# Differential attention: the fourth group's values projected beside its own heads, its norms in single columns

### Which function is being tuned?

```python
def diff_attention(h, w_qkv, w_o, lq1, lk1, lq2, lk2, subln_g, lambda_init):
    qkv = h @ w_qkv
    q, k, v = jnp.split(qkv, 3, axis=-1)
    ...
        s = jnp.einsum('bqhmd,bshmd->bhmqs', qblk, k).astype(jnp.float32) * scale
        s = s - slopes[None, :, None, None, None] * dist.astype(jnp.float32)
        s = jnp.where(dist >= 0, s, NEG_INF)
        p = jax.nn.softmax(s, axis=-1)
        a = p[:, :, 0] - lam * p[:, :, 1]
        return jnp.einsum('bhqs,bshe->bqhe', a.astype(v.dtype), v)
    ...
    o = rmsnorm(o, subln_g) * (1.0 - lambda_init)
    return o.reshape(B, S, DIFF_HEADS * DIFF_V_DIM) @ w_o
```

### What does the change do?

Four things change. (1) In groups two and three the pv of head 3 is issued behind the first key unit instead of ahead of the key block; ScalarE's and VectorE's order follows (head 3's copy and square behind one more unit; the last output block is added to h ahead of one `lo_unit`). The loops over these groups become plain Python loops on TensorE, ScalarE and VectorE; SyncE's stays. (2) The four value units of group four are no longer projected in group three's key and value block (TensorE returns after the keys), but among group four's heads, into PA instead of PD; the wait for the values moves from the first transposition to the first pv. The scores follow the value units 0 and 2, and output unit 0. (3) A half's norm: the sums are four matmuls with one column of ones as the moving operand, so they give a column per head and token block; mean, root and reciprocal work on these four columns (`hcol`), and four transpositions of the broadcast columns put them back in PC, from where the product reads them. Sums and transpositions stand inside output units 2 and 3. (4) In `diff_scores` the two halves' first matmuls come first, then the two second ones, and the last four units' parts begin with unit 1.

```diff
-                for m in range(2):
-                    half = slice(64 * m, 64 * m + 64)
-                    dst = PC[:, 512 * m:512 * m + 384]
-                    pe.matmul(dst[:, 0:P], q_sb[half, j, Q0], k_sb[half, j, 0:P], start=True, stop=True)
-                    ins = pe.matmul(dst[:, P:3 * P], q_sb[half, j, Q1], k_sb[half, j, :], start=True, stop=True)
+                halves = [slice(64 * m, 64 * m + 64) for m in range(2)]
+                for m, half in enumerate(halves):
+                    pe.matmul(PC[:, 512 * m:512 * m + P], q_sb[half, j, Q0], k_sb[half, j, 0:P],
+                              start=True, stop=True)
+                for m, half in enumerate(halves):
+                    ins = pe.matmul(PC[:, 512 * m + P:512 * m + 3 * P], q_sb[half, j, Q1], k_sb[half, j, :],
+                                    start=True, stop=True)
...
-                    if kq == 0 and behind:
-                        diff_turn(g, 3)
-                        diff_pv(g, 2)
-                    if kq == 1:
+                    if kq == 0:
                         if behind:
+                            diff_turn(g, 3)
+                            diff_pv(g, 2)
+                        else:
                             diff_pv(g, 3)
-                        else:
-                            head_norm_sums(g)
...
+                if g == 2:
+                    return
...
+            def half_norm_sums(i):
+
+                pe.wait_ge(dif["o_sq"], GROUPS + i)
+                for c in range(4):
+                    ins = pe.matmul(PC[:, 512 * i + c:512 * i + c + 1],
+                                    k_flat[:, 512 * i + c * P:512 * i + (c + 1) * P], ones[:, 0:1],
+                                    start=True, stop=True)
+                ins.then_inc(dif["o_ssq"], 1)
+
+            def half_norm_spread(i):
+
+                pe.wait_ge(dif["o_rstd"], GROUPS + i)
+                for c in range(4):
+                    ins = pe.transpose(PC[:, 512 * i + c * P:512 * i + (c + 1) * P],
+                                       hcol[:, 4 * i + c:4 * i + c + 1].broadcast_to([P, P]), ident[:])
+                ins.then_inc(dif["o_spread"], 1)
...
+            pe.wait_ge(dif["q_evac"], 4)
+            value_unit(0)
+            diff_scores(3, 0)
+            value_unit(1)
+            value_unit(2)
+            diff_scores(3, 1)
+            diff_turn(3, 0)
+            value_unit(3)
+            o_unit(dif, 3, b4, 0, 0, False)
+            diff_scores(3, 2)
+            diff_turn(3, 1)
+            diff_pv(3, 0)
+            pe.wait_ge(dif["v_evac"], 4)
+            o_unit(dif, 3, b4, 1, 1, False)
             diff_scores(3, 3)
             diff_turn(3, 2)
             diff_pv(3, 1)
+            pe.wait_ge(dif["biased"], 16)
+            o_unit_around_norm(2, 0, 3)
+            diff_turn(3, 3)
             diff_pv(3, 2)
-            pe.wait_ge(dif["biased"], 16)
-            half_norm_sums(0)
-            o_unit(dif, 3, b4, 3, 3, False)
-            diff_turn(3, 3)
             diff_pv(3, 3)
-            half_norm_sums(1)
+            o_unit_around_norm(3, 1, 2)
+            last_part(dif, B_DIFF + 15, 1, 0)
+            last_part(dif, B_DIFF + 15, 1, 1)
             last_part(dif, B_DIFF + 15, 0, 0)
```

More of the change, by code:

```diff
@@ L102, in trunk @@
         rcol = sb("rcol", [P, 2, TB])
+        hcol = sb("hcol", [P, DIFF_GROUP * TB])
         ident = sb("ident", [P, P])
@@ L998, in diff_turn @@
             def diff_turn(g, j):
-                if j == 0:
+                if j == 0 and g < 3:
                     pe.wait_ge(dif["v_evac"], g + 1)
@@ L1030, in _ @@
             key_value_blocks(0, B_DIFF + 3, 4, True)
-            with pe.Fori(1, 3) as g:
+            for g in (1, 2):
                 b4 = g * 4 + (B_DIFF + 2)
@@ L1398, in beside_key_value_blocks @@
             def beside_key_value_blocks(g, b4, j0, behind):
-                for t in range(8):
+                for t in range(4 if g == 2 else 8):
                     hi_unit(act, b4, j0 + t + AHEAD)
-                    if behind and t == 0:
-                        evac_probs(dif, g, 4, 3, 3 * P)
-                        diff_o_evac(g, 2)
+                    if t == 0:
+                        if behind:
+                            evac_probs(dif, g, 4, 3, 3 * P)
+                            diff_o_evac(g, 2)
+                        else:
+                            diff_o_evac(g, 3)
+                            diff_norm(g)
                     if behind and t == 1:
@@ L1422, in _ @@
             beside_key_value_blocks(0, B_DIFF + 3, 4, True)
-            with act.Fori(1, 3) as g:
+            for g in (1, 2):
                 b4 = g * 4 + (B_DIFF + 2)
@@ L2017, in beside_key_value_blocks @@
                 dve.wait_ge(dif["group_ready"], g + 1)
-                for t in range(8):
+                for t in range(3 if g == 2 else 8):
+                    if g == 2 and t == 2:
+                        diff_norm_first(g)
                     lo_unit(dve, b4, j0 + t + AHEAD)
-                    if t == (4 if behind else 3):
+                    if g < 2 and t == (4 if behind else 3):
                         diff_norm_first(g)
@@ L2033, in _ @@
             beside_key_value_blocks(0, B_DIFF + 3, 4, 4 * B_DIFF + 16, True)
-            with dve.Fori(1, 3) as g:
+            for g in (1, 2):
                 b4 = g * 4 + (B_DIFF + 2)
@@ L2053, in half_norm_last @@
             def half_norm_last(i):
[L2054 to L2057 removed]
                 out = o_sb[:, 2 * i:2 * i + 2].rearrange("p c t -> p (c t)")
[L2059 to L2060 removed]
+                dve.wait_ge(dif["o_spread"], i + 1)
@@ L2062, in _ @@
+                dve.scalar_tensor_tensor(out=out, in0=out, scalar=subln[:], in1=PC[:, 512 * i:512 * i + 512],
+                                         op0=ALU.mult, op1=ALU.mult).then_inc(dif["o_normed"], 1)
             b4 = B_DIFF + 14
-            for j in range(4):
-                diff_bias_max(3, j)
-                if j >= 1:
-                    add_block(dif, b4, j - 1, pair[(j - 1) % 2][:], j - 1)
-                if j < 3:
-                    lo_unit(dve, b4, j + AHEAD)
-                    diff_combine(3, j)
```

125 lines of the change are left out of this document (82 added, 43 removed).

### Where does the old version spend its time?

One profiled execution on the slowest core, in us unless ns is written; L12 is line 12 of the kernel. 1 busy time (PEld: TensorE's weight loads), 2 busy tenths in 40 slices (PEclk: granted clock), 3 DMA queues, 4 the chain that ended last, 5 costly groups with the idle time before them and its releaser, 6 DMA issues.

```text
span 2401.9 us, 36305 instructions
## 1 busy us (share of the span) xinstructions
PE 2365.2 (98%) x14782; PEld 2103.2 (88%) x14782; DVE 1753.4 (73%) x2050; ACT 1186.1 (49%) x1368; POOL 8.6 (0%) x19
## 2 busy tenths in 40 slices
PE   8999999999999999999999999999999999999998
PEld 7998889888888888888899989889888888888887
DVE  7766677877878777777966866787676766666667
ACT  6644445654444444444534444466544444444444
POOL 1000000000000000000000000000000000000000
PEclk9999999999999999999999999999999999999999
DMA  8553434455555555555464554445555555555552
GB/s 303 188 175 106 140 106 141 165 196 186 190 192 184 194 186 188 191 192 193 154 213 148 170 175 143 172 137 179 181 188 192 192 192 188 185 187 191 190 188 95
DMA packets 213530, 424.93 MB, mean 177 GB/s; under 512 B 6960, under 2 KB 7232, under 8 KB 213312
## 3 DMA queue, kind: packets, MB, share of 16 engines
q1 hardware_dynamic: 212464, 421.57, 52.4%
q0 software_dynamic: 688, 1.96, 0.3%
q10 hardware_dynamic: 288, 0.11, 0.0%
HBM read 421.52 MB, written 2.10 MB: 176 GB/s over the span
## 4 chain that ended last, share of the span: by engine, by line
PE 94%; DVE 4%; ACT 1%; issue 0%; DMA 0%; SPq 0%; ACTq 0%; DVEq 0%
PE pair L353 34%; PE pair L355 17%; PE pair L327 13%; PE pair L329 13%; PE pair L328 13%; DVE wlo L244 1%; PE pair L663 1%; ACT whi L236 0%; PE pair L654 0%; PE pair L674 0%; PE pair L653 0%; DMA raw<-in_x_w_kv 0%; PE pair L675 0%; PE pair L676 0%; PE pair L976 0%
## 5 line engine op out<-in xcount | busy, mean ns | idle before, releaser
L244 DVE TENSOR_TENSOR wlo<-raw,whi 128x2048 fp32r<-128x2048 f32 x395 | 903.2, 2289 | 320.5 <-ACT whi L236 319.6
L236 ACT ACTIVATE whi<-raw 128x2048 fp32r<-128x2048 f32 x395 | 755.0, 1914 | 680.0 <-PE pair L355 404.3
L353 PE MATMUL pair<-xx,whi 128*128 128x512 f32 x2880 | 1002.9, 394 | 1.3
L355 PE MATMUL pair<-xx,wlo 128*128 128x256 f32 x2880 | 800.0, 278 | 0.0
L353 PEld LDWEIGHTS pair<-xx,whi 128*128 128x128 f32 x2880 | 539.9, 187 | 130.1 <-issue 5.3
L355 PEld LDWEIGHTS pair<-xx,wlo 128*128 128x128 f32 x2880 | 541.3, 188 | 0.1
L327 PE MATMUL pair<-xx,whi 128*128 128x256 f32 x1184 | 342.6, 289 | 6.1 <-DVE wlo L1492 2.6
L329 PE MATMUL pair<-xx,wlo 128*128 128x256 f32 x1184 | 335.6, 283 | 0.0
L328 PE MATMUL pair<-xx,whi 128*128 128x256 f32 x1184 | 335.5, 283 | 0.0
L327 PEld LDWEIGHTS pair<-xx,whi 128*128 128x128 f32 x1184 | 227.6, 192 | 17.3 <-issue 12.8
L328 PEld LDWEIGHTS pair<-xx,whi 128*128 128x128 f32 x1184 | 227.7, 192 | 1.2 <-issue 1.0
(11 more groups left out here) (215 smaller groups left out, 2694.3 us busy)
## 6 DMA issues: line engine op xcount, KB each, us to landing
raw<-in_ffn_w_up SPq DMA_DIRECT2D x176, 1024.0 KB, 5.0
raw<-in_ffn_w_down SPq DMA_DIRECT2D x88, 1024.0 KB, 5.0
raw<-in_diff_w_qkv SPq DMA_DIRECT2D x48, 1024.0 KB, 5.1
raw<-in_swa_w_qkv SPq DMA_DIRECT2D x20, 1024.0 KB, 5.1
raw<-in_x_w_kv SPq DMA_DIRECT2D x16, 1024.0 KB, 7.3
raw<-in_swa_w_o SPq DMA_DIRECT2D x16, 1024.0 KB, 5.0
raw<-in_diff_w_o SPq DMA_DIRECT2D x16, 1024.0 KB, 5.1
raw<-in_x_w_q SPq DMA_DIRECT2D x8, 1024.0 KB, 5.5
```

Of the source, the lines that this page charges most:

```text
L236: act.activation(whi[:, s], raw[:, s], ACT.Copy).then_inc(hi_ready, 1)
L244: dve.tensor_tensor(wlo[:, s], raw[:, s], whi[:, s].bitcast(F32), ALU.subtract)\
L353: pe.matmul(banks[m], whi[:, s, k, w], act2[:, c].rearrange("p a t -> p (a t)"), start=c == 0, stop=False, skip_group_check=True)
L355: ins = pe.matmul(banks[m][:, 0:SEQ], wlo[:, s, k, w], act2[:, c, 0], start=False, stop=last and k == 3, skip_group_check=True)
```

### How fast was the old version?

| | us |
|---|---|
| median of three runs | 2402.93 (2402.73 to 2404.46) |
| the profiled execution | 2403.76 |
| its span | 2401.9 |
| TensorE busy | 2365.2 |
| VectorE busy | 1753.4 |
| ScalarE busy | 1186.1 |

### What was expected?

TensorE, busy 98% of the span, was taken to bound the kernel; -1.10 - 3.95 + 1.36 + 0.11 = -3.6 us brought the median of 2402.93 to 2399.3, with an 8-in-10 range of 2397.6 to 2402.2.

### Did it help?

Run time stayed within half a per cent, down by 0.18%.

The changed kernel took 2398.78 us (median of 18 runs, 2397.85 to 2399.37), the kernel before 2402.93 (18 runs, 2402.12 to 2404.46): a ratio of 0.9982 with a 95% interval of 0.9975 to 0.9989, 4.15 us or 0.17% less. The forecast was 2399.3, with a range of 2397.6 to 2402.2 and "within 0.2%" as the likeliest case.

The account below looks back on a forecast made before the run.

Parts of the forecast that it names:

- Part 1: Groups two and three: pv of head 3 moved behind the first key unit; net 0.55 us per group, -1.10 for both.
- Part 2: Fourth group: value units moved between the heads; waits 0.26 and 0.74 go, third value unit's weight split costed at nothing.
- (b): Fourth group: pv of heads 2 and 3 back to back, second needs the first's copy; wait 0.73 and 0.08.
- (c): Last norm: weights of the second of the last four units wanted at 7.41, ready at 7.6; wait of 0.2 us.
- the waits 0.74 and 1.67: Two of six TensorE waits in the fourth group's stretch before the change; 0.74 was for the last head's copied probabilities.
- Waits left: Fourth group: waits (a) to (d) with restarts come to 1.62 us, so 3.95 of 5.57 go.
- (a): Third output unit's stretch waits until VectorE has read the last scores: 0.15 us, and 0.1 for the restart.
- (d): Behind the last norm: PA free at 10.85 after the last output block's add, TensorE there by 10.6; wait of 0.2.
- Norm passes: Fourth group's norms in columns: sums and transpositions together 1.54 a half against 0.86, +1.36 us for both halves.
- Scores and loops: Score blocks' matmuls reordered, costed at 0 (bounds 10.5 us to either side for 16 blocks); loops written out, nothing.

### Why the forecast held, step by step

The total came from the steps named, but it is closer than they are: two terms of the last stretch missed in opposite directions, and that they nearly cancel is luck.

- **Part 1:** forecast 0.55 a round, measured 0.58 and 0.57, and 0.54 when undone alone. The wait that takes the old one's place (0.48) has its releaser and its size.
- **Part 2:** the value units between the heads cost nothing of their own: no TensorE wait names the third value unit's split (the only bracketed waits of the last stretch, up to the last four units, are (b) and (c)). But the step was priced as if the waits they remove were theirs alone. Of the four combinations of values and norms, the last stretch is 113.76 with neither change, 114.36 with columns only, 120.17 with values between the heads and 512-column norms, and 111.03 with both. Neither half gained alone as it was written. But the loss of the columns alone goes with the clock: with 128 columns of ones, where the clock stayed, they took the stretch to 113.07, 0.69 less than with neither change. In the new order a reciprocal of 3.35 us stands ahead of both a softmax and a split; columns without the reordering leave the waits 0.74 and 1.67. (The third kernel keeps the order that was written for the columns; another order for wide norms was not tried.)
- **Waits left:** forecast 1.62, measured 1.96. (b) was exact, 0.81 with its restart. (a) was 0.26 for 0.15, (c) 0.34 for 0.2, and the small wait at the second spread (0.13 with its restart) was not foreseen. (d) was 0.19 for 0.2. So 3.61 of the 5.57 went, not 3.95.
- **Norm passes:** forecast +1.36, measured about +0.94. The sums of a half cost 0.89 instead of 0.99 (a second matmul that stands at 1558.86 would have stood at 1557.73 + 0.24 without them): passes one and two start 0.03 apart. The transpositions cost 0.44 instead of 0.55: the sum had a return of 0.11 for them, and where another transposition follows (1563.05 to 1563.49) none is seen. The step of 0.11 for a one-column pass, a choice between bounds of 0 and 0.19, is right (0.112 for each added one). The Trainium skill (TensorEngine Tiling (Array Packing), Instruction Overhead) puts a matmul of free size 1 at some 60 cycles; the runs show 0.11 us a pass whether it moves 1 or 128 columns, each behind a weight load of 128 columns.
- **Offsets:** 0.34 more in waits, 0.42 less in passes. The rest of the last stretch (2.73 less against 2.48 forecast) is partly these offsets (0.08); the other 0.17 is not attributed.
- **What I did not weigh:** the clock. The forecast went by rows at a granted clock of 1.00 (2.4 GHz) throughout. In the trace of the changed kernel it held, where eight one-column passes follow ordinary matmuls; in those with 24 of them, or with eight behind two waits, it did not. The one loss whose cost was worked out took 1.5 us, over a third of the gain.
- **Scores and loops:** both costed at 0, both 0 when tried alone.

### What carries over to other kernels?

An operation made short pays where the order puts it ahead of something that another engine waits for, so price the two edits together: here they gave 2.73 us together, where the short norms alone gave at most 0.69 and the new order with the long norms lost 6.4. Where one-column passes were no shorter than 128-column ones, the wider ones cost nothing, and the runs with them lost the clock less often. And measure a change of 0.1% by start-to-start lengths between fixed instructions, not by medians alone.

### What did the runs show of the hardware?

- One-column passes with weights of 128 columns follow each other at 0.112 us, the step of 128-column passes.
- The granted clock fell from 1.00 to 0.50, from 2.4 to 1.2 GHz, behind 24 one-column passes and about 12 ordinary matmuls, with TensorE issuing without a wait; in the trace with 128-column passes of the same length it did not. A busy engine in the profile (2.00 of 2.00 us at 0.50) is thus no proof of full clock. The Trainium skill (TensorE: Matmul & The Clock Gate, Part 1) calls the throttled state the default, which activity of the array releases. Both levels that it names, 1.2 and 2.4 GHz, are in these rows.
- Waits of 3.58 and 0.73 us a microsecond apart were followed by the low clock too, and so was one of 4.15; those of 0.74 and 1.67 us of the kernel before, with 512-column passes around them, were not.
- Executions differ: for the same instructions, behind the same wait (bracket 1.03), one trace has 0.50 from 336 to 338 us and another 1.00.
